# The order of the first loads, and first slots split between the tiles of x

**Trace summary.** How to read it: one execution, slowest core, us unless ns; L and a number is a source line. 1 busy time by engine, 2 the same in 40 slices (tenths; PEclk the granted TensorE clock), 3 DMA queues, 4 the chain that set the end, 5 groups by cost and what they waited for, 6 DMA issues and landing times.

```text
span 2669.8 us, 31994 instructions
## 1 busy us (share of the span) xinstructions
PE 2569.5 (96%) x12012; PEld 2020.1 (76%) x12012; DVE 1595.6 (60%) x2685; ACT 1035.1 (39%) x1607; POOL 1155.6 (43%) x1447
## 2 busy tenths in 40 slices
PE   7999998999999999999999999998999997999998
PEld 6888877888888777777777788886887765766676
DVE  4644665767666644434343555555988964366666
ACT  3222253343433354333333422225345665445442
POOL 4665632333333345334343366564553433433331
PEclk9999998999999999999999999999999998999999
DMA  3323221111111122222222132222222112211111
GB/s 126 103 95 103 95 69 40 57 63 64 63 56 48 56 88 87 67 74 80 73 77 74 56 111 95 88 95 80 95 97 70 60 44 71 88 63 56 56 56 40
DMA packets 58856, 198.62 MB, mean 74 GB/s; under 512 B 6992, under 2 KB 9552, under 8 KB 58704
## 3 DMA queue, kind: packets, MB, share of 16 engines
q1 hardware_dynamic: 55824, 192.90, 21.4%
q10 hardware_dynamic: 2880, 3.67, 0.5%
HBM read 192.09 MB, written 2.10 MB: 73 GB/s over the span
## 4 chain that ended last, share of the span: by engine, by line
PE 88%; DVE 8%; ACT 2%; issue 1%; DMA 1%; SPq 0%; DVEq 0%; ACTq 0%
PE psum L312 23%; PE psum L314 22%; PE psum L313 22%; PE psum L1744 3%; PE psum L2548 1%; PE psum L2533 1%; DVE psum L886 1%; PE psum L425 1%; PE psum L2551 1%; PE psum L2987 1%; PE psum L1750 1%; PE psum L1132 1%; PE psum L2964 1%; PE psum L2524 1%; PE psum L2836 1%
## 5 line engine op out<-in xcount | busy, mean ns | idle before, releaser
L293 POOL TENSOR_TENSOR wlo<-raw,whi 128x256 fp32r<-128x256 f32 x1436 | 1155.1, 836 | 1480.7 <-ACT whi L278 1480.2
L312 PE MATMUL psum<-xh,whi 128*128 128x512 f32 x1832 | 770.3, 420 | 15.2 <-DVE xl L406 8.5
L314 PE MATMUL psum<-xh,wlo 128*128 128x512 f32 x1832 | 719.5, 393 | 0.0
L313 PE MATMUL psum<-xl,whi 128*128 128x512 f32 x1832 | 718.6, 392 | 0.0
L278 ACT ACTIVATE whi<-raw 128x1024 fp32r<-128x1024 f32 (+1 forms) x367 | 378.9, 1037 | 831.4 <-PE psum L314 807.2
L312 PEld LDWEIGHTS psum<-xh,whi 128*128 128x128 f32 x1832 | 347.1, 189 | 99.3 <-issue 33.3
L313 PEld LDWEIGHTS psum<-xl,whi 128*128 128x128 f32 x1832 | 347.4, 190 | 76.3 <-issue 13.7
L314 PEld LDWEIGHTS psum<-xh,wlo 128*128 128x128 f32 x1832 | 346.2, 189 | 76.3
L484 DVE TENSOR_TENSOR xT<-psum,xT 128x512 f32<-128x512 f32 x248 | 166.0, 686 | 197.3 <-PE psum L314 197.1
L312 PE MATMUL psum<-pool_yh,whi 128*128 128x512 f32 x256 | 101.7, 397 | 0.0
L313 PE MATMUL psum<-pool_yl,whi 128*128 128x512 f32 x256 | 101.3, 396 | 0.0
(11 more groups left out here) (539 smaller groups left out, 4434.9 us busy)
## 6 DMA issues: line engine op xcount, KB each, us to landing
raw<-weights_dram SPq DMA_DIRECT2D x335, 512.0 KB, 3.2
raw<-weights_dram SPq DMA_DIRECT2D x32, 384.0 KB, 2.9
xin<-x_dram SPq DMA_DIRECT2D x4, 512.0 KB, 6.5
mla_xrot<-sq ACTq DMA_DIRECT2D x32, 64.0 KB, 2.0
out_dram<-y SPq DMA_DIRECT2D x4, 512.0 KB, 2.6
g_masks<-gdn_masks_dram ACTq DMA_DIRECT2D x1, 384.0 KB, 4.1
par<-params_dram SPq DMA_DIRECT2D x1, 326.5 KB, 3.0
mwork<-positions_dram ACTq DMA_DIRECT2D x1, 256.0 KB, 2.7
```

The lines of the kernel that those rows point to most:

```text
L293: last = pool.tensor_tensor(wlo[:, q, part], raw[:, q, part], whi[:, q, part].bitcast(F32), ALU.subtract)
L312: pe.matmul(gbank(b), whi[:, q, c:c + P], h, start=k == 0, stop=False)
L313: pe.matmul(gbank(b), whi[:, q, c:c + P], l, start=False, stop=False)
L314: done = pe.matmul(gbank(b), wlo[:, q, c:c + P], h, start=False, stop=k == nk - 1)
```

**Timings so far.**

| what | value |
|---|---|
| time, median of 3 runs | 2672.21 us (2669.5 to 2673.18) |
| the profiled execution's own time, and its span | 2671.62 us, 2669.8 us |
| TensorE (PE) busy | 2569.5 us, 96% of the span |
| VectorE (DVE), ScalarE (ACT), GpSimd (POOL) busy | 60%, 39%, 43% |
| chain that ended last | TensorE 88%, VectorE 8%, ScalarE 2%, DMA 1% |
| mean granted TensorE clock | 0.985 |

**Computes.**

```python
def rmsnorm(x, g):
    xf = x.astype(jnp.float32)
    y = xf * lax.rsqrt(jnp.mean(xf * xf, axis=-1, keepdims=True) + EPS)
    return (y * g.astype(jnp.float32)).astype(x.dtype)

def pool_mixer(h, w_in, w_grp, scale, w_out):
    u, gate = jnp.split(h @ w_in, 2, axis=-1)      # h = rmsnorm(x, norm_g[0])
    ...

for i in range(DEPTH):
    h = rmsnorm(x, norm_g[i])
    ...                                            # pool, gdn, mla, pool; then even and odd
    x = x + y.astype(x.dtype)
```

**Patch.** x block 0 is issued first, then the parameters and the first weight slot, then the other blocks of x. The first layer's per-tile work on ScalarE and VectorE moves into the load stage, and the high half of slot k/2 is made after each even tile k. GpSimd signals each piece of the first slot's low half, and the first product waits for the piece that it needs, not for the whole slot. A one-column activation on ScalarE comes first.

```diff
+        first_lo = sem("first_lo")
 # load_slots
                     for j in range(len(s["items"])):
-                        load_slot(sp, sec, 0, j)
+                        if (sec, 0, j) != W.at_start[0]:
+                            load_slot(sp, sec, 0, j)
 # slot_lo
                 last = pool.tensor_tensor(wlo[:, q, part], raw[:, q, part], whi[:, q, part].bitcast(F32), ALU.subtract)
+                if (sec, i, j) == W.at_start[0] and c + LO_PIECE < n:
+                    last.then_inc(first_lo, 1)
             last.then_inc(lo_ready[q], 1)
 # product
-            if m == k0 == 0:
+            if halves and k0 + 2 < nk:
+                pe.wait_ge(first_lo, k0 // 2 + 1)
+            elif m == k0 == 0 or halves:
                 pe.wait_ge(lo_ready[q], W.uses(sec, i, j) + 2)
 # load_x
             def sync(sp):
                 for b in range(BLOCKS):
                     c = slice(b * D // BLOCKS, (b + 1) * D // BLOCKS)
                     sp.dma_start(xin[:, :, c], T["x"][0].rearrange("(t p) d -> p t d", p=P)[:, :, c])\
                       .then_inc(x_landed[b], 16)
+                    if b == 0:
+                        sp.dma_start(par[:, :], T["params"]).then_inc(consts_in, 16)
+                        load_slot(sp, *W.at_start[0])
 ...
+            def scalar(act):
+                act.activation(Rt[:, 0:1], bias[:, 0:1], ACT.Copy).then_inc(*ae.done("table"))
+                for k in range(KD):
+                    behind("scalar", act, n, k)
+                    if k % 2 == 0:
+                        slot_hi(act, *W.at_start[k // 2])
+
             def vector(dve):
                 for k in range(KD):
                     dve.wait_ge(*te.at(f"x {k}"))
                     dve.tensor_copy(xT[:, k, :], wbank(1 + k % 3)).then_inc(*ve.done(f"x {k}"))
+                    if k:
+                        behind("vector", dve, n, k - 1)
+                behind("vector", dve, n, KD - 1)
 # norm, first_product
                 for k in range(KD):
-                    product(pe, sec, i, j, 0, xh, xl, [ve.of(f"lo {k}") for k in range(KD)], k, k + 1)
+                    product(pe, sec, i, j, 0, xh, xl, [ve.of(f"lo {k}") for k in range(KD)], k, k + 1,
+                            halves=(sec, i, j) == W.at_start[0])
                     between(k)
 # the engines' programs
-        small.append((par[:, :], T["params"]))
 ...
-            act.wait_ge(consts_in, 16 * len(small) + len(BIASES))
-            for first in W.at_start:
-                slot_hi(act, *first)
+            act.wait_ge(consts_in, 16 * (len(small) + 1) + len(BIASES))
```

More of the change, by code:

```diff
@@ L293, in slot_lo, with product @@
                 last = pool.tensor_tensor(wlo[:, q, part], raw[:, q, part], whi[:, q, part].bitcast(F32), ALU.subtract)
+                if (sec, i, j) == W.at_start[0] and c + LO_PIECE < n:
+                    last.then_inc(first_lo, 1)
             last.then_inc(lo_ready[q], 1)
-        def product(pe, sec, i, j, m, hi, lo, waits=None, k0=0, k1=None, between=None):
+        def product(pe, sec, i, j, m, hi, lo, waits=None, k0=0, k1=None, between=None, halves=False):
             q = W.pos(sec, j)
@@ L359, in load_x @@
             x_landed = [sem(f"x_landed{b}") for b in range(BLOCKS)]
-            te, ve = steps("load_x", "tensor", "vector")
+            ae, te, ve = steps("load_x", "scalar", "tensor", "vector")
             def sync(sp):
@@ L381, in vector @@
                     dve.tensor_copy(xT[:, k, :], wbank(1 + k % 3)).then_inc(*ve.done(f"x {k}"))
+                    if k:
+                        behind("vector", dve, n, k - 1)
+                behind("vector", dve, n, KD - 1)
             x_ready.append([ve.at(f"x {k}") for k in range(KD)])
-            return {"sync": sync, "tensor": tensor, "vector": vector, "steps": {"tensor": [te], "vector": [ve]}}
+            return {"sync": sync, "tensor": tensor, "scalar": scalar, "vector": vector,
+                    "steps": {"tensor": [te], "vector": [ve]}}
         def norm(n, gain, summed=False):
@@ L3341, in _ @@
             credit(dve, "vector")
-            dve.wait_ge(consts_in, 16 * len(small) + len(BIASES))
+            dve.wait_ge(consts_in, 16 * (len(small) + 1) + len(BIASES))
             for st in stages:
@@ L3351, in _ @@
             credit(pe, "tensor")
-            pe.wait_ge(consts_in, 16 * len(small) + len(BIASES))
+            pe.wait_ge(consts_in, 16 * (len(small) + 1) + len(BIASES))
             for st in stages:
```

**Predicted.** From the first product, TensorE (to 26.3 us) and ScalarE's path (about 26.8 us) bound the start; the second slot's product moves from 34.46 to near 27 us, about 7 us off 2672.2: 2665.2 us, range 2661.5 to 2669.0.

**Outcome.** The edit hardly moved the run time (-0.23%).

| | before | after |
|---|---|---|
| median of 10 runs each | 2671.22 us (2669.5 to 2673.31) | 2665.24 us (2662.83 to 2667.61) |
| ratio after/before, 95% interval | | 0.9977 (0.9967 to 0.9987) |
| the profiled execution's own time, and its span | 2671.62 us, 2669.8 us | 2665.25 us, 2663.4 us |
| first product starts | 19.77 us | 15.04 us |
| second slot's product starts (from the chain) | 34.46 us | 28.75 us |

What follows compares the result with a forecast made beforehand.

Steps and rivals of the forecast that it cites:

- The wait for the first product is what the change removes: Before the first product: TensorE's wait of 7.46 us, to 19.77 us, shrinks and the product starts 6 us earlier.
- The transposes end near 13.8 us and the first product can start there: Load stage: table load, two tiles and slot 0's halves fit under the x loads; first product 6 us earlier.
- the prediction had 1.3 us: Load stage: with slot 0 ahead of x blocks 1 to 3, the last x block lands about 1.3 us later.
- Two limits from the first product on: First eight steps: TensorE 12.5 us, to 26.3 us; ScalarE 9.3 us, then last low half and step, about 26.8 us.
- The shorter wait keeps the clock up: First steps: the shorter wait ahead of the first product also keeps TensorE's clock up; full-clock steps take about 1.56 us.
- the 2 us that the prediction had set aside for it: First steps: if the half clock comes once again, some 2 us are lost.
- What follows is TensorE-bound and moves forward as it is: After the second slot's product starts, near 27 us against 34.46 us: all moves forward, about 7 us of 2672.2.
- The way to slower that the prediction named: First eight steps: TensorE gaps, half clock, about 3.1 us each; second product at 39 us, 2677 us; slower by over 0.2%: 0.03.

**Why the prediction was right, and where its steps missed.**

The main cause: neither part of the change pays by itself, and together they take away TensorE's wait of 7.46 us ahead of the first product and the half clock behind it. With the new load order alone the second slot's product starts 0.35 us earlier (the kernel took 2670.88 us, ratio 0.9996, 0.9987 to 1.0005), because ScalarE still makes all four high halves first and waits for the last slot to land. With the rest of the change alone, the old load order put back, it starts 1.15 us earlier (2669.55 us, ratio 0.9991, 0.9982 to 1.0), because ScalarE then sits behind the first slot until 12.92 us and the clock falls again. With both it starts 5.71 us earlier, at 28.75 us against 34.46 us, and the kernel took 2665.24 us against 2671.22 us.

Runs with idle transposes on TensorE (of the identity, their results unused) split the 5.71 us along one path. Keeping the clock up in the kernel before, with the wait filled and nothing moved, gives 1.96 us (34.46 to 32.50). The halves made between the tiles, with the old load order and the clock kept up, give another 1.83 us (32.50 to 30.67). The earlier landing of the first slot gives the last 1.92 us (30.67 to 28.75). Another path would share them out otherwise, since the parts hang on each other. The 1.83 us also hold the function table's early load, which stood in the kernel before from 12.50 to 13.79 us, between the landing of the first slot and its high half; no run takes it out by itself, so its share is not shown.

Step by step (a step of the kernel is the product of one tile of x with the first slot, and the sum of the tile's squares):

- The wait for the first product is what the change removes: right. It was 7.46 us, and the first product moved from 19.77 to 15.04 us.
- "The transposes end near 13.8 us and the first product can start there": this step failed. The last tile's transposes start at 14.65 us, the product is issued at 15.04 us, and the transposes end at 15.28 us. Two things were missed. The last block of x landed 1.8 us later than before (12.9 us against 11.1 us), where the prediction had 1.3 us: with the new load order alone, and no low half between VectorE's copies, the transposes ended at 14.53 us. And VectorE now makes low halves between its copies: the last tile reuses the bank of tile 4 (counted from 0), whose copy (13.83 to 14.51 us) stands behind two low halves of 0.89 and 0.73 us. The first slot, too, landed at 8.5 us and not at 7.5 us, but ScalarE was busy with the first tile until 8.87 us.
- Two limits from the first product on, eight steps of 1.56 us on TensorE and 9.3 us on ScalarE (the third square, five tiles and three slots): ScalarE's was the right one to count up to the sixth step, and nearly right in size. The third square starts at 16.88 us and the last ends at 26.31 us, 9.4 us. It starts 1.5 us later than predicted (15.4 us), 1.24 us of it because the first product did, the rest because the first step took 1.81 us; so the second slot's product came at 28.75 us and not at 27 us. The chain leaves ScalarE at the sixth tile's low half, which took VectorE 1.32 us and not the 0.73 to 0.75 us that it takes while GpSimd stands still; the last three steps are TensorE's. The second slot's high half, one of the three counted, brought nothing when it was made earlier, ahead of the third square: the second slot's product stood at 28.90 us.
- The shorter wait keeps the clock up: right. The granted clock is 1.00 from 15 to 24 us, where it was 0.50 from 18 to 24 us before. The fall alone was worth 1.96 us, near the 2 us that the prediction had set aside for it.
- What follows is TensorE-bound and moves forward as it is: right through the first layer; the lead is 5.71 us at the second slot's product and still 5.71 us at 338 us. The piecewise wait for the first slot's low half had nothing to save: its four pieces end at 13.23 us, ahead of the first product at 15.04 us; that is read from the trace and was not tried by a run.
- The way to slower that the prediction named, gaps in every step and the half clock in all eight, did not come. With the old load order put back the half clock returned for the first step, which took 3.35 us.

That the predicted 2665.2 us and the measured 2665.24 us agree so closely is luck: the prediction took 7 us off 2672.2 us, while the stretch gave 5.7 us, the medians differ by 5.98 us, and the kernel before came to 2671.22 us in ten runs. The term that was mis-sized is the start of the first product, 13.8 us for 15.04 us.

The clock's two levels show in the windows. The Trainium skill, page "TensorE: Matmul & The Clock Gate", section "What's actually happening", says that the array's clock is gated by how busy TensorE has been of late, and names two rates for it. The traces agree: most windows stand at 1.00 or 0.50 (2.4 or 1.2 GHz), and the values between are read as windows in which it changed; with the wait filled by idle transposes the first step took 1.79 us instead of 3.32 us, with its data there at the same time (first product at 19.82 and 19.77 us).

**What to carry to other kernels.**

A load that is moved forward pays only if the engine that uses it gets to it earlier, and work that is interleaved pays only if its data has landed; time the two together, and test each alone before crediting either. When a long gap ahead of a matmul stretch closes, count the half clock behind it, 1.96 us here, as a term of its own. Where an engine's queue alternates two kinds of work, follow the queue in order: an operation that looks early enough by its data can still stand behind another one's wait.

**What the runs showed of the hardware.**

- TensorE's waits of 7.46, 5.23 and 3.85 us ahead of the first product, and of 4.21 us ahead of the last transposes, were followed by the half clock; one of 2.26 us between transposes and one of 1.82 us ahead of the first product were not. The 52 idle transposes that filled the longest of them took 5.84 us and bought 1.96 us.
- VectorE's low half of a tile takes 0.73 to 0.75 us while GpSimd stands still, and anything from 0.74 to 1.34 us while GpSimd splits a slot; a stretched one stands last on the chain's stretch ahead of a step (1.32 us in the kernel after, 1.21 us with the second slot's high half moved). The Trainium skill, page "SBUF — State Buffer", section "SBUF: two separate sides", says that a VectorE operation with two SBUF inputs and a GpSimd operation that reads SBUF exclude each other on a shared port pair. The traces agree: the low half reads two SBUF tiles, and where it overlaps one of GpSimd's pieces by more than 0.15 us, one of the two is stretched. In the kernel after the low half at 22.39 us is one that is stretched itself; the low half at 19.17 us is not stretched (0.75 us), but GpSimd's piece that starts behind it takes 1.29 us, where a piece without such an overlap takes 0.72 to 0.76 us. The copy out of PSUM stays at 0.68 to 0.69 us.
